# The key mask of an attention stage, added by TensorE into the score sums instead of by VectorE

### What is the reference?

```python
_, idx = lax.top_k(score, k_sel)              # 64 of the causal keys
att = jnp.einsum('btngd,btknd->btngk', qg, k[b_idx, idx]) * HEAD_DIM ** -0.5
att = jnp.where(valid, att, -jnp.inf)
p = jax.nn.softmax(att, axis=-1)
o = jnp.einsum('btngk,btknd->btngd', p, v[b_idx, idx])    # then o @ w_out
```

### What does the change do?

The mask is now a matmul: for each head, an identity in bf16 times `keep` is written into the head's PSUM region, and the score matmul accumulates onto it. VectorE takes the maximum straight from PSUM; its add is gone. ScalarE reads the scores for exp from PSUM and writes `p1`. A PSUM bank is thus free for the job four later when exp has read it, not when the add has; and the wait for a free `p1` buffer moves from VectorE to ScalarE. The first scores of a block also wait for its mask.

```diff
@@ -905,13 +905,17 @@
                 tb, h0, nh = JOBS1[n]
                 K = P * (tb + 1)
                 if n >= 4:
-                    pe.wait_ge(S("s1_read"), n - 3)
+                    pe.wait_ge(S("e1_ready"), n - 3)
+                else:
+                    pe.wait_ge(S("keep_ready"), 1 + tb)
                 keep_busy(wk[:, n % 4, :], 2)
                 for b in range(nh):
                     hd = h0 + 2 * b
                     hs = slice(64 * (hd % 2), 64 * (hd % 2) + 64)
                     o = wk[:, n % 4, b * K:(b + 1) * K]
-                    last = mm(o, qT1[hs, hd // 2, tb * P:(tb + 1) * P], kT1[hs, hd // 4, 0:K], start=True, stop=True)
+                    mm(o, id_bf[:, :], keep[:, tb, 0:K], start=True, stop=False, skip_group_check=True)
+                    last = mm(o, qT1[hs, hd // 2, tb * P:(tb + 1) * P], kT1[hs, hd // 4, 0:K], start=False, stop=True,
+                              skip_group_check=True)
                 last.then_inc(S("s1_psum"), 1)
 
             def transposed1(n):
@@ -1528,9 +1532,11 @@
                 tb, h0, nh = JOBS1[n]
                 K = P * (tb + 1)
                 act.wait_ge(S("m1_ready"), n + 1)
+                if n >= 3:
+                    act.wait_ge(S("pT1_psum"), n - 2)
                 for b in range(nh):
                     ks = slice(b * K, (b + 1) * K)
-                    last = A(p1[:, n % 3, ks], p1[:, n % 3, ks], ACT.Exp, bias=small[:, n % 2, 1, b:b + 1], scale=HD ** -0.5,
+                    last = A(p1[:, n % 3, ks], wk[:, n % 4, ks], ACT.Exp, bias=small[:, n % 2, 1, b:b + 1], scale=HD ** -0.5,
                              accum_out=small[:, n % 2, 2, b:b + 1])
                 last.then_inc(S("e1_ready"), 1)
 
@@ -2143,15 +2149,9 @@
 
             def largest1(n):
                 tb, h0, nh = JOBS1[n]
-                K = P * (tb + 1)
                 dve.wait_ge(S("s1_psum"), n + 1)
-                if n >= 3:
-                    dve.wait_ge(S("pT1_psum"), n - 2)
-                s = p1[:, n % 3, :].rearrange("p (a k) -> p a k", a=nh)
-                TT(s, wk[:, n % 4, :].rearrange("p (a k) -> p a k", a=nh),
-                   keep[:, tb, 0:K].unsqueeze(1).to_broadcast([P, nh, K]), ALU.add).then_inc(S("s1_read"), 1)
-                dve.wait_ge(S("s1_read"), n + 1)
-                link(V.tensor_reduce(small[:, n % 2, 0, 0:nh], s, AXIS.X, ALU.max))
+                link(V.tensor_reduce(small[:, n % 2, 0, 0:nh], wk[:, n % 4, :].rearrange("p (a k) -> p a k", a=nh),
+                                     AXIS.X, ALU.max))
                 TS(small[:, n % 2, 1, 0:nh], small[:, n % 2, 0, 0:nh], -HD ** -0.5, None, ALU.mult)\
                     .then_inc(S("m1_ready"), 1)
 
```

### Where does the old version spend its time?

How to read it: one execution, slowest core, us unless ns; L and a number is a source line. 1 busy time by engine, 2 the same in 40 slices (tenths; PEclk the granted TensorE clock), 3 DMA queues, 4 the chain that set the end, 5 groups by cost and what they waited for, 6 DMA issues and landing times.

```text
span 1371.4 us, 22188 instructions
## 1 busy us (share of the span) xinstructions
PE 1314.0 (96%) x8303; PEld 1137.6 (83%) x8330; DVE 905.7 (66%) x1425; ACT 670.8 (49%) x1128; POOL 431.1 (31%) x229
## 2 busy tenths in 40 slices
PE   6999999999898999999999999999999988999998
PEld 6877999977656799998878888799999956899998
DVE  6976333345967533333663776479999986598997
ACT  5755444444346544444354544255555533455554
POOL 3004444443602444444344321220000002344453
PEclk9999999999979999999899999999999999999999
DMA  7026656646103566664366533344545413265663
GB/s 223 16 94 198 184 184 184 189 126 205 42 0 122 172 194 186 185 184 127 108 217 182 154 93 92 86 134 151 154 123 157 149 62 114 88 190 179 188 193 123
DMA packets 166365, 197.15 MB, mean 144 GB/s; under 512 B 9981, under 2 KB 131325, under 8 KB 166269
## 3 DMA queue, kind: packets, MB, share of 16 engines
q1 hardware_dynamic: 164939, 191.54, 46.0%
q10 hardware_dynamic: 1362, 4.74, 1.1%
HBM read 195.20 MB, written 1.05 MB: 143 GB/s over the span
## 4 chain that ended last, share of the span: by engine, by line
PE 68%; DVE 22%; issue 4%; ACT 3%; DMA 1%; POOL 1%; DVEq 0%; SPq 0%; ACTq 0%
PE acc L629 22%; PE wk L577 11%; PE wk L579 11%; PE wk L578 11%; DVE LO L1805 4%; DVE arena L2314 2%; PE acc L608 2%; PE wk L914 1%; DVE arena L2125 1%; PE acc L577 1%; DVE arena L1816 1%; DVE LO L448 1%; PE acc L1060 1%; PE wk L1034 1%; DVE arena L2313 1%
## 5 line engine op out<-in xcount | busy, mean ns | idle before, releaser
L448 POOL TENSOR_TENSOR LO<-raw,HI 128x1024 fp32r<-128x1024 f32 (+1 forms) x160 | 381.3, 2389 | 853.4 <-ACT HI L1279 811.6
L1279 ACT ACTIVATE HI<-raw 128x1024 fp32r<-128x1024 f32 (+3 forms) x382 | 364.6, 996 | 164.3 <-PE acc L629 66.2
L577 PE MATMUL wk<-XH,HI 128*128 128x256 f32 x1296 | 370.6, 286 | 4.5 <-DVE XL L1838 3.7
L578 PE MATMUL wk<-XL,HI 128*128 128x256 f32 x1296 | 367.3, 283 | 0.0
L579 PE MATMUL wk<-XH,LO 128*128 128x256 f32 x1296 | 367.2, 283 | 0.0
L448 DVE TENSOR_TENSOR LO<-raw,HI 128x1024 fp32r<-128x1024 f32 (+1 forms) x160 | 199.2, 1247 | 162.8 <-ACT HI L1279 162.4
L577 PEld LDWEIGHTS wk<-XH,HI 128*128 128x128 f32 x1296 | 249.1, 192 | 9.3 <-issue 5.6
L578 PEld LDWEIGHTS wk<-XL,HI 128*128 128x128 f32 x1296 | 249.1, 192 | 2.0
L579 PEld LDWEIGHTS wk<-XH,LO 128*128 128x128 f32 x1296 | 249.0, 192 | 0.0
L629 PE MATMUL acc<-HI,HH 128*128 128x512 f32 x424 | 132.0, 392 | 3.8 <-DVE HL L2357 3.0
L629 PE MATMUL acc<-LO,HH 128*128 128x512 f32 x424 | 131.0, 390 | 0.0
(11 more groups left out here) (352 smaller groups left out, 1964.2 us busy)
## 6 DMA issues: line engine op xcount, KB each, us to landing
raw<-in_mlp_w SPq DMA_DIRECT2D x128, 512.0 KB, 4.3
raw<-in_w_in SPq DMA_DIRECT2D x100, 512.0 KB, 4.2
raw<-in_w_up SPq DMA_DIRECT2D x44, 512.0 KB, 4.0
raw<-in_w_down SPq DMA_DIRECT2D x44, 256.0 KB, 3.2
raw<-in_att_w_in SPq DMA_DIRECT2D x16, 512.0 KB, 4.3
raw<-in_w_ssd_proj SPq DMA_DIRECT2D x16, 512.0 KB, 3.7
raw<-in_att_w_out SPq DMA_DIRECT2D x8, 512.0 KB, 4.3
raw<-in_w_out SPq DMA_DIRECT2D x8, 512.0 KB, 4.2
```

The source lines that it names most:

```text
L448: tensor_tensor(LO[:, s, cs], raw[:, s % 2, "ab".index(part), 0:m], HI[:, s, cs].bitcast(F32), ALU.subtract).then_inc(S(f"lo_{part}"), 1)
L577: mm(o, lh, rh, start=start, stop=False, skip_group_check=skip)
L578: mm(o, lh, rl, start=False, stop=False, skip_group_check=skip)
L1279: A(HI[:, s, j * m:(j + 1) * m], raw[:, s % 2, j, 0:m], ACT.Copy).then_inc(S(f"hi_{part}"), 1)
```

### How long did it take before?

| | |
|---|---|
| time, median of 3 runs | 1373.31 us (1371.93 to 1375.88) |
| the profiled execution: time | 1373.31 us |
| its span in the trace | 1371.4 us |
| TensorE matmul busy | 1314.0 us (96%) |
| VectorE busy | 905.7 us (66%) |
| ScalarE busy | 670.8 us (49%) |
| mean granted TensorE clock | 0.984 |
| the stage of the 12 jobs | 383 to 434 us of the span |

### What did the forecast say?

The prediction took TensorE to bound the job loop: 3.2 us for mask columns plus 1.0 for weight changes minus 1.5 given back at the end, 2.7 us more, so 1376.0 us, between 1372.0 and 1381.0.

### Did it help?

The edit cost 0.66% of the run time.

| | before | after |
|---|---|---|
| time, median of 5 runs | 1373.31 us (1371.93 to 1375.88) | 1382.98 us (1381.22 to 1384.09) |
| ratio, 95% interval | | 1.0066 (1.0050 to 1.0082) |
| the profiled execution: time, span | 1373.31, 1371.4 us | 1382.51, 1380.6 us |
| VectorE busy | 905.7 us | 896.3 us |
| TensorE matmul busy | 1314.0 us | 1328.1 us |

The change makes the kernel slower by 9.7 us. VectorE is busy for 9.4 us less (its twelve adds took 8.2 us in the trace before, 685 ns each), and the job loop is 10.3 us longer, which is the whole difference (9.2 us between the two spans, as the loop also began 1.4 us earlier).

What follows compares the result with a forecast made beforehand.

Steps and rivals of the forecast that it cites:

- The bound and the place: Steady part of the job loop: TensorE is the bound; the add lies on the path only at the loop's end.
- the sign of the sum: Whole kernel: the terms sum to 2.7 us more, that is, slower.
- one term of the sum: Job loop on TensorE: changing weights between the bf16 mask and the f32 scores, estimated at 1.0 us in all.
- TensorE is the bound there, VectorE has slack: Job loop, 406 to 424 us: TensorE busy 17.84 of 18 us, VectorE 16.19, so the add costs nothing there.
- four score matmuls in a late job: Steady part of the loop: four score matmuls take 1.06 us of the 3.22 us TensorE chain per job.
- The mask's columns cost 3.2 us: TensorE, 12 jobs: 512 added columns per job take 0.27 us at the full clock, 3.2 us in all.
- Changing weights costs 1.0 us in all: TensorE in the job loop: switching between bf16 mask and f32 score weights adds an estimated 1.0 us.
- The end of the loop gives back 1.5 us: After the last scores: removing the add gives back 0.67 to 2.5 us, taken as 1.5.
- The clock rises at the same moment as before, so that the added work is paid at the full clock: First jobs, at granted clock 0.50: if the rise keeps its moment, added work moves behind it at full-clock price.
- The strongest way to clearly slower: 32 mask matmuls each expose a weight load, first five jobs pay half-clock price: 1381.5 us; slower by over 0.3%: 0.32.

### Why was the prediction wrong?

The prediction was a change of +2.7 us (1376.0 us); measured was +9.7. The bound and the place were read rightly, the sign of the sum too; one term of the sum was seven times too small, and it named the wrong step for it.

**The main cause.** Each mask matmul loads weights on 128 rows of the array, each score matmul on 64, and at every step from one to the other time is lost, because the load of the new weights does not run behind the matmul before it: in the changed kernel the load of a mask's weights starts together with its matmul, at 383.52 us, and with masks on 64 rows 0.21 us ahead of it, at 387.16 for 387.37. With the masks of a job grouped ahead of its scores, the same matmuls took 2.43 us in a four-head job where the changed kernel took 3.67, and 1.28 in a two-head job where it took 1.59. The steps therefore cost about 4 x 1.24 + 8 x 0.3 = 7.4 us of the 10.3 us by which the loop grew. It is the rows and not the types: with bf16 masks in the alternating order, but on the 64 rows of the scores, a mask went down from 0.22 us to the 0.11 us of its columns, and the loop was 3.4 us longer than before in the place of 10.3. Nor is it the sum on a region just written: with each mask issued one head earlier the score pair behind a mask stayed at 0.72 us. That the load alone fills the lost time is not shown.

Point by point:

- *TensorE is the bound there, VectorE has slack.* Right. VectorE lost 9.4 busy us of 905.7 and the loop won only 0.7 us by it, while the period of a late job grew by what TensorE got, 3.20 to 3.72 us. (The prediction's four score matmuls in a late job are two, of two records each; its sums do not use the count.)
- *The mask's columns cost 3.2 us.* Near, with luck: 0.43 us in each of four jobs at half clock and 0.22 in each of eight when grouped, 3.5 us. It took 0.27 us a job, half of the 0.54 of two fillers, where 512 mask columns at the full clock took 0.22, and left out the half clock; the two errors nearly cancel. (The fifth job of the changed kernel was at half clock too, which moves 0.2 us more here.)
- *Changing weights costs 1.0 us in all.* This is the step that failed: 7.4 us, and by the step between 128 and 64 rows, not by the one between bf16 and f32 that it named. No row stood behind the 1.0 us, and no run shows it. The kernel before had a row to size it by: a load of the fillers' bf16 weights took 107 ns there, and with two steps for each of 32 masks 64 x 0.107 = 6.8 us.
- *The end of the loop gives back 1.5 us.* Half of it: 0.7 us (11.11 to 10.38), which is the add alone. The late start of the last VectorE operation stayed, because in VectorE's order it stands behind one that waits for ScalarE.
- *The clock rises at the same moment as before, so that the added work is paid at the full clock.* It did not: before, the granted clock rose to 1.00 at about 403 us, after at about 409, in both with the scores of the sixth job, so that the added work of five jobs was paid at half clock. Masks and steps added 1.67 us to each of the first four jobs, and at the full clock 1.1; that is about 2.2 us of the 10.3, and the fifth job (2.84 us for 2.00) makes it some 0.3 more. The 7.4 us of the main cause are counted at the clock that was granted, so these 2.5 us are no further term.
- *The strongest way to clearly slower* was told as a weight load left open by each of the 32 masks and five jobs at half clock, 1381.5 us (its own terms, 9.5 added for 1.5 given back, make 1381.3). In kind that is what happened, at 1382.98, but by steps in both directions, and a chance of 0.32 for slower by over 0.3% was too little.

The terms as measured: 3.5 of columns and 7.4 of open loads, less 0.7 at the end, are about 10.2 us of the loop's 10.3.

The Trainium skill, "TensorE: Matmul & The Clock Gate", section "LDWEIGHTS (loading the stationary operand)", says that a load takes its time by columns, not by rows; by its formula 128 columns are an estimated 107 ns. For the bf16 identity of 128 columns the traces agree: its 32 loads took 110 ns each in the changed kernel, 131 with the masks grouped, and 119 on 64 rows. For f32 weights on 128 rows they do not: 64 columns took 144 ns (the weighted sum) and 128 columns 153 (the transposes). The same page of the Trainium skill, section "The mechanism", says that a load overlaps with running matmuls only when the row groups differ. The runs differ from that: masks on the same 128 rows hid each other's loads (0.43 us for four at half clock, columns alone), masks and scores on the same 64 rows did too, and where 128 rows met 64 they did not.

With the mask of the whole job as one matmul, in the place of one of the two fillers, the job period at the full clock was that of before (3.20 us) and the end was 0.7 us shorter: that is all that the shift of work from VectorE is worth here, and it does not show in the time (1372.12 us beside 1372.95).

### What carries over to other kernels?

Work taken from an engine with slack gives back only what stands on the path, here 0.7 us of 8.2 us of adds, while work given to the engine that bounds the stage is paid in full. Before small matmuls are put between others, compare the rows that their weights occupy: keep the rows equal, or group the matmuls by rows, since a step between 128 and 64 rows cost 0.15 to 0.2 us each time (a late job has two steps more than with its masks grouped, 0.30 us, a four-head job six more, 1.24 us) and in all more than the added columns did. An estimate in the sum that has no row behind it should get the widest range of all.

### What did the runs show of the hardware that was not expected?

- On equal rows (masks on the 64 rows of their scores), bf16 and f32 weights alternate at almost no cost. At half clock a score pair took 0.53 us for 0.50 in the kernel before. At the full clock it went down to 0.43, from 0.53, so that the second head of a late job took 0.11 + 0.43 = 0.54 us with its mask and 0.53 without: the mask was free there.
- The clock can fall on an engine that shows no gap: with more fillers ahead of the loop, the changed kernel's granted clock went from 1.00 to 0.50 at 388.5 us, while TensorE was busy for 100% of every stretch from 376 to 412, and came back at about 409; the kernel before, with the same fillers, kept 1.00. It is one execution each: that the steps between 128 and 64 rows made it fall is argued, not shown.
- The loop of the kernel before is 41.5 us long at the full clock (with ten more fillers ahead of it) and 50.3 with the low clock at its start: 8.7 us, nearly what the change cost. The grant differs between executions of one kernel, so a difference of a microsecond here is read from the lines of the chain, not from the median.
